# Rotary queries of two heads in one PSUM tile, with the halves swapped by DMA, in a two-layer hybrid attention kernel

## The diff under test

- The 64 swapped columns per head leave w_uq (3072 to 2304 elements a partition). A rotary tile now holds the 64 rotary features of two heads: 4 rotary tiles a layer instead of 8, of 3 matmuls each.
- ScalarE copies the tile in fp32 to SBUF (`qraw`). SyncE's queue swaps the halves of 32 partitions with four DMAs of 64 KB into `qswap`. VectorE then multiplies `qraw` by cos and `qswap` by sin on 128 partitions and adds them, one set of three instructions for a pair of heads and a half of the tokens.
- `place_ropes` puts that VectorE step some tiles behind its rotary tile: after 56 matmuls' worth of tiles in layer 0, after 42 in layer 1.
- The result holds heads 2p and 2p+1 in the lower and upper 64 partitions of qrT[2p]; two DMAs cross it over into qrT[2p+1].
- The table of cos and sin grows from 128x1024 to 128x2048 fp32 (0.5 to 1 MB). To make room, the pooling weights of layer 0 move into the part of wq that w_uq no longer fills.

```diff
         h, half = i // 4, i // 2 % 2
-        prep.append(("qn" if i % 2 == 0 else "qr", h, half))
+        if i % 2 == 0:
+            prep.append(("qn", h, half))
+        elif h % 2 == 0:
+            prep.append(("qr", h // 2, half))
...
+    return place_ropes(l, out + [("mod",) + p for p in pieces])
+
+
+TILE_WORK = {"win": 8, "px": 8, "qn": 3, "qr": 3, "kn": 2, "v": 2, "pool": 3, "pooly": 1, "mod": 1}
+
+
+def place_ropes(l, steps):
+
+    out, due = [], []
+    for s in steps:
+        out.append(s)
+        due = [(left - TILE_WORK.get(s[0], 0), name) for left, name in due]
+        while due and due[0][0] <= 0:
+            out.append(due.pop(0)[1])
+        if s[0] == "qr":
+            due.append((56 if l == 0 else 42, ("rope",) + s[1:]))
+    return out + [name for _, name in due]
+
+
+
+QUERIES_LAST = (("qn", 3, 1), ("qr", 1, 1))
...
-    din("maskb", (128, 24)); din("cs", (128, T)); din("poolA", (128, 2176))
+    din("maskb", (128, 24)); din("cs", (128, 2 * T)); din("poolA", (128, 2176))
...
-    din("w_in", (DEPTH, 128, 8 * IN_W)); din("g_qT", (128, DEPTH, 3)); din("w_uq", (DEPTH, 128, 3072))
+    din("w_in", (DEPTH, 128, 8 * IN_W)); din("g_qT", (128, DEPTH, 3)); din("w_uq", (DEPTH, 128, 2304))
...
-        pwblk = [sb("pwblk%d" % i, (128, 2, 128), BF) for i in range(DEPTH)]
...
-        cs = sb("cs_s", (128, T), F32)
+        cs = sb("cs_s", (128, 2 * T), F32)
         wq = sb("wq", (128, 3, 1024), BF)
         wkv = sb("wkv", (128, 2, 1024), BF)
+        pwblk = [wq[:, 2, 768:1024].rearrange("p (c n) -> p c n", c=2), sb("pwblk1", (128, 2, 128), BF)[:, :, :]]
...
+        cosT, sinT = cs[:, 0:T], cs[:, T:2 * T]
...
+        wqk = wq[:, :, :].rearrange("p a b -> p (a b)")[:, 0:2304].rearrange("p (k n) -> p k n", k=3)
+        qraw = [work[:, W_ROPE:W_ROPE + 512], work[:, W_SQ + 1536:W_SQ + 2048]]
+        qswap = [work[:, W_ROPE + 512:W_ROPE + 1024], work[:, W_SQ + 2048:W_SQ + 2560]]
...
-                        ins = e.matmul(psG[b], wq[:, k, c0:c0 + 128], sqs[:, k, hsl(half)], start=(k == 0), stop=(k == 2))
+                        ins = e.matmul(psG[b], wqk[:, k, c0:c0 + 128], sqs[:, k, hsl(half)], start=(k == 0), stop=(k == 2))
...
+                    other = copied != (h % 2 == 1)
                     for s, v in at("pe", free_of["S", l, u, c], ("ctxk", l) if c == 0 else ("kr bf", l, c - 1),
                                    ("kr both", l, c - 1) if c and copied else None,
-                                   ("qr both" if copied else "qr out", l, h, t // 4)):
-                        e.wait_ge(s, v)
-                    ins = e.matmul(psG[banks.of["S", l, u, c]], qrT[h][rows, t * 128:(t + 1) * 128],
+                                   ("qr both" if other else "qr out", l, h // 2, t // 4)):
+                        e.wait_ge(s, v)
+                    ins = e.matmul(psG[banks.of["S", l, u, c]], qrT[h // 2 * 2 + other][rows, t * 128:(t + 1) * 128],
...
+                    elif step[0] == "qr":
+                        _, pair, half = step
+                        name, n = ("qr", l, pair, half), 2 * pair + half
+
+                        for s, v in at("act", name, ("qr out", l, 0, half) if pair else None,
+                                       *((("kr out", l, 1), ("mix", l - 1, 3, 1) if l else None) if n == 0 else
+                                         (("nkv", l, 0), ("nkv", l, 1)) if n == 1 else ())):
+                            e.wait_ge(s, v)
+                        e.activation(out=qraw[half], in_=psG[banks.of[name]], func=AF.Copy).then_inc(
+                            sig("a_qr", ("free", name), ("qraw", l, pair, half)), 1)
...
-                               ("pool", l, 1, 1), ("qr", l, 3, 1), ("st", l, 0)):
+                               ("pool", l, 1, 1), ("qn", l, 3, 1), ("qr", l, 1, 1), ("qr out", l, 1, 1), ("st", l, 0)):
...
+            def rope_queries(l, pair, half):
+
+                raw, swap, made = qraw[half], qswap[half], ("qr out", l, pair, half)
+                for s, v in at("dve", ("qraw", l, pair, half), ("qswap", l, pair, half), "cs"):
+                    e.wait_ge(s, v)
+                e.tensor_tensor(out=raw, in0=raw, in1=cosT[:, hsl(half)], op=ALU.mult).then_inc(
+                    sig("d_rope", made + ("a",)), 1)
+                e.tensor_tensor(out=swap, in0=swap, in1=sinT[:, hsl(half)], op=ALU.mult).then_inc(
+                    sig("d_rope", made + ("b",)), 1)
+                for s, v in at("dve", made + ("a",), made + ("b",), ("S", l - 1, NU - 1) if l else None):
+                    e.wait_ge(s, v)
+                e.tensor_tensor(out=qrT[2 * pair][:, hsl(half)], in0=raw, in1=swap, op=ALU.add).then_inc(
+                    sig("d_rope", made), 1)
...
-                else:
-                    _, h, half = tile
-                    for s, v in at("dve", ("S", l - 1, NU - 1) if l else None):
-                        e.wait_ge(s, v)
-                    rope(name, half, qrT[h][0:64, hsl(half)], ("qr out", l, h, half))
...
+                    elif step[0] == "rope":
+                        rope_queries(l, *step[1:])
...
-                e.dma_start(out=wq[:, :, :].rearrange("p k n -> p (k n)"), in_=dr["w_uq"][l]).then_inc(
+                e.dma_start(out=wq[:, :, :].rearrange("p k n -> p (k n)")[:, 0:2304], in_=dr["w_uq"][l]).then_inc(
...
+                def swap_halves(pair, half):
+
+                    for s, v in at("sp", ("qraw", l, pair, half)):
+                        e.wait_ge(s, v)
+                    for r in range(0, 128, 64):
+                        for a, b in ((r, r + 32), (r + 32, r)):
+                            e.dma_start(out=qswap[half][a:a + 32, :], in_=qraw[half][b:b + 32, :]).then_inc(
+                                sig("qswap%d" % half, ("qswap", l, pair, half), by=16), 16)
+
+                def queries_both(pair, half):
+
+                    for s, v in at("sp", ("qr out", l, pair, half)):
+                        e.wait_ge(s, v)
+                    for a, b in ((0, 64), (64, 0)):
+                        e.dma_start(out=qrT[2 * pair + 1][a:a + 64, hsl(half)],
+                                    in_=qrT[2 * pair][b:b + 64, hsl(half)]).then_inc(
+                            sig("qboth%d" % (2 * pair + half), ("qr both", l, pair, half), by=16), 16)
+
+                swap_halves(0, 0)
+                swap_halves(0, 1)
                 for s, v in at("sp", ("kr out", l, 1), ("win", l, 5)):
                     e.wait_ge(s, v)
                 e.dma_start(out=dr["krT_out"][l, :, :], in_=krT).then_inc(sig("kro", ("kro", l), by=16), 16)
@@ -1579,17 +1644,16 @@
                     keys = slice(512 + half * 512, 1024 + half * 512)
                     e.dma_start(out=krall[64:128, keys], in_=krall[0:64, keys]).then_inc(
                         sig("kboth%d" % half, ("kr both", l, half), by=16), 16)
-                for h in range(4):
-                    for half in range(2):
-                        for s, v in at("sp", ("qr out", l, h, half)):
-                            e.wait_ge(s, v)
-                        e.dma_start(out=qrT[h][64:128, hsl(half)], in_=qrT[h][0:64, hsl(half)]).then_inc(
-                            sig("qboth%d" % (2 * h + half), ("qr both", l, h, half), by=16), 16)
+                for half in range(2):
+                    queries_both(0, half)
+                    swap_halves(1, half)
+                for half in range(2):
+                    queries_both(1, half)
...
-                                   ("Ofull", l, p - 4) if p > 3 else ("qr", l, 3, 1) if p > 2 else
+                                   ("Ofull", l, p - 4) if p > 3 else ("pooly", l, 1, 1) if p > 2 else
...
-    cs[0:32] = cos.T
-    cs[32:64] = cos.T
-    cs[64:96] = -sin.T
-    cs[96:128] = sin.T
-    return cs
+    return np.concatenate([np.tile(cos.T, (4, 1)), np.tile(np.concatenate([-sin.T, sin.T]), (2, 1))], axis=1)
...
-        cols += list(range(r, r + 64)) + list(range(r + 32, r + 64)) + list(range(r, r + 32))
+        cols += list(range(r, r + 64))
```

More of the change, by code:

```diff
@@ L145, in stage_steps @@
                 out.append(("mod",) + pieces.pop(0))
-    return out + [("mod",) + p for p in pieces]
-QUERIES_LAST = (("qr", 3, 1),)
+    return place_ropes(l, out + [("mod",) + p for p in pieces])
[11 more added lines that the diff above has]
+QUERIES_LAST = (("qn", 3, 1), ("qr", 1, 1))
 TILE_STEPS = ("win", "px", "v", "pool", "pooly", "kn", "qn", "qr", "mod")
@@ L889, in reciprocals @@
             def reciprocals(l, p):
-                for s, v in at("act", ("R", l, p), ("gateR", l, p - 2) if p > 1 else ("qr out", l, 3, 1)):
+                for s, v in at("act", ("R", l, p), ("gateR", l, p - 2) if p > 1 else ("qr out", l, 1, 1)):
                     e.wait_ge(s, v)
@@ L1023, in rope @@
                 roped.append(made)
-                for out1, rows, name in ((ropeA, slice(0, 64), "a"), (ropeB, slice(64, 128), "b")):
+                for out1, rows, table, name in ((ropeA, slice(0, 64), cosT, "a"), (ropeB, slice(64, 128), sinT, "b")):
```

(17 more changed lines are left out.)

## The computation

```python
u = h @ w_in                                   # h: modulated RMSNorm of x, (tokens, 1024)
q = (rmsnorm(cq, g_q) @ w_uq).reshape(B, L, 4, 192)      # per head: 128 plain + 64 rotary
q_nope, q_rope = q[..., :128], q[..., 128:]
x1, x2 = x[..., :32], x[..., 32:]              # apply_rope, on q_rope and on kr
rope(x) = concatenate([x1 * cos - x2 * sin, x2 * cos + x1 * sin])
s = (q_nope @ k_nope.T + q_rope @ k_rope.T) * 192 ** -0.5
o = softmax(s) @ v
y = x + gate * (concat([silu(g_mla) * o, silu(g_pool) * pool, silu(g_conv) * conv]) @ w_out)
```

## The kernel as it stood

| | |
|---|---|
| time, median of 3 runs | 467.04 us (466.14 to 467.38) |
| profiled execution | 466.06 us, span 464.5 us on its slowest core |
| TensorE busy | 424.1 us (91%), 2996 matmuls |
| VectorE busy | 317.4 us (68%) |
| ScalarE busy | 248.5 us (53%) |
| GpSimd busy | 98.4 us (21%) |
| chain that ended last, by engine | TensorE 60%, ScalarE 14%, VectorE 9%, issue 9%, DMA 6% |
| granted TensorE clock, mean of each core | 0.979 to 0.985 |

### Profiler output for the unedited kernel

The page is one execution under the profiler, slowest core; times in us unless marked ns, Lnnn a source line. Parts: engine busy times, 40 slices in busy tenths (PEclk is TensorE's granted clock), DMA queues, the critical chain, the costliest instruction groups (busy, mean ns, idle before and its releaser), DMA issues.

```text
span 464.5 us, 9281 instructions; the slowest of 8 cores (462.5 to 464.5 us)
## 1 busy us (share of the span) xinstructions
PE 424.1 (91%) x2996; PEld 224.6 (48%) x2996; DVE 317.4 (68%) x515; ACT 248.5 (53%) x385; POOL 98.4 (21%) x195
## 2 busy tenths in 40 slices
PE   0659999999999899999999899999999899999992
PEld 0224454645454355555544344744443455556582
DVE  2347507858766999996446616648866999995477
ACT  0710029451327888895346867131328988883452
POOL 0740020421624022222402000000504122222000
PEclk9969999999999999999999999999999999999998
DMA  7999999999599999999497974174493999999037
GB/s 197 231 169 170 173 184 160 168 166 199 92 163 161 144 191 209 185 189 192 84 159 135 151 138 80 26 190 66 73 162 55 170 193 187 201 187 155 1 117 247
DMA packets 120495, 71.07 MB, mean 153 GB/s; under 512 B 104576, under 2 KB 108672, under 8 KB 118784
## 3 DMA queue, kind: packets, MB, share of 16 engines
q0 software_dynamic: 11760, 32.38, 43.4%
q1 hardware_dynamic: 108256, 38.05, 41.7%
q10 hardware_dynamic: 432, 0.04, 0.1%
HBM read 69.54 MB, written 6.82 MB: 164 GB/s over the span
## 4 chain that ended last, share of the span: by engine, by line
PE 60%; ACT 14%; DVE 9%; issue 9%; DMA 6%; SPq 0%; POOL 0%; DVEq 0%; ACTq 0%; POOLq 0%
PE psS L490 20%; ACT work L886 8%; PE psS L674 8%; PE psO L490 5%; DVE work L1221 3%; DMA work<-w_mod 3%; PE psS L568 3%; PE psO L661 3%; PE psS L614 3%; DMA xT_s<-xT 2%; ACT hT L886 2%; PE psS L431 2%; PE psS L534 2%; PE psS L628 2%; PE psS L346 2%
## 5 line engine op out<-in xcount | busy, mean ns | idle before, releaser
L1221 DVE CUSTOM_DVE_ANT_1 work<-psS,maskb_s 128x1536 f32<-128x1536 f32 x64 | 112.0, 1752 | 11.2 <-PE psS L614 5.6
L490 PE MATMUL psS<-hT,ring 128*128 128x512 bf16 x440 | 104.1, 383 | 1.6 <-ACT hT L806 1.2
L886 ACT ACTIVATE work<-work,lowest 128x1536 bf16<-128x1536 f32 x52 | 81.7, 1571 | 10.9 <-DVE lowest L1221 10.4
L490 PEld LDWEIGHTS psS<-hT,ring 128*128 128x128 bf16 x440 | 42.4, 99 | 52.8 <-issue 5.7
L614 PE MATMUL psS<-knT,qnT 128*128 128x512 bf16 x192 | 51.9, 380 | 1.0 <-DVE lowest L1221 1.0
L674 PE MATMUL psS<-mixT,ring 128*128 128x512 bf16 x184 | 41.3, 379 | 0.0
L628 PE MATMUL psS<-krall,qrT 64*128 64x512 bf16 x192 | 34.2, 380 | 6.7 <-DVE lowest L1221 6.7
L661 PE MATMUL psO<-work,hT 128*128 128x256 bf16 x288 | 35.4, 273 | 0.8 <-ACT work L893 0.8
L843 ACT ACTIVATE mixT<-psS,bias 128x512 bf16<-128x512 f32 x13 | 8.4, 690 | 50.0 <-DVE bias L982 41.9
L1464 POOL TENSOR_TENSOR work<-work,mixT 128x256 f32<-128x256 f32 x32 | 21.5, 671 | 57.5 <-ACT work L893 51.5
L1246 DVE SCALAR_TENSOR_TENSOR xT_s<-psS,modT,xT_s 128x512 f32<-128x512 f32 x23 | 17.3, 751 | 22.7 <-PE psS L674 22.6
(11 more groups left out here) (198 smaller groups left out, 680.0 us busy)
## 6 DMA issues: line engine op xcount, KB each, us to landing
ring<-w_in POOLq DMA_DIRECT2D x9, 1024.0 KB, 16.3
work<-w_mod POOLq DMA_DIRECT2D x27, 256.0 KB, 10.3
xT_s<-xT SPq DMA_DIRECT2D x8, 512.0 KB, 10.5
ring<-w_out POOLq DMA_DIRECT2D x4, 1024.0 KB, 11.2
mslot<-w_mod POOLq DMA_DIRECT2D x13, 256.0 KB, 12.8
ring<-w_in POOLq DMA_DIRECT2D x4, 512.0 KB, 11.7
ckvT_out<-work SPq DMA_DIRECT2D x4, 512.0 KB, 4.9
yT<-xT_s SPq DMA_DIRECT2D x4, 512.0 KB, 3.6
```

The costliest lines, as they stand in the source:

```text
L490: ins = e.matmul(psG[b], slot[:, k * w + off:k * w + off + 128], hT[:, k, hsl(half)], start=(k == 0), stop=(k == 7))
L886: e.activation(out=prob[u % 5], in_=ssb[u % 2], func=AF.Exp, scale=-1.0, bias=lowest[:, u % 4:u % 4 + 1], accum_out=sums[:, u % 4:u % 4 + ...
L1221: e.tensor_tensor_reduce(out=ssb[u % 2].rearrange("p (a b) -> p a b", a=6), in0=psS[u % 2][:, :].rearrange("p (a b) -> p a b", a=6), in1=m ...
```

## Measured

| | before | after |
|---|---|---|
| median | 467.04 us | 464.99 us |
| span of the profiled execution, slowest core | 464.5 us | 463.5 us |
| TensorE busy | 424.1 us, 2996 matmuls | 418.0 us, 2972 matmuls |
| VectorE busy | 317.4 us | 297.2 us |
| ScalarE busy | 248.5 us | 252.6 us |

A forecast was written before the change was run, and what follows sets the result against it. The prediction took TensorE as the bound in the two projection stages: 467.0 - 9.1 (24 query matmuls gone) + 0.3 (a late swap and the larger table) = 458.2 us, range 456.8 to 461.0.

The forecast's parts named there:

- TensorE bounds the two projection stages: Projection stages: TensorE busy for all 38 us of 110 to 148 and all 52 us of 290 to 342.
- the price of a matmul: Query tiles: 12 matmuls a layer go at 0.378 us each, 4.5 us a layer, 9.1 us over both.
- whatever leaves TensorE's order shortens the stage in full: Both projection stages: removed query matmuls had no idle time ahead, so all 9.1 us come off.
- the latency of the swap is hidden: Before the rope: swap mostly landed within about 21 and 16 us; 0.3 us allowed for lateness and larger table.
- The strongest way to a loss: Rope: swap DMAs land serially, 29 us; TensorE stalls about 8 and 13 us, about 479 us; slower 0.03.
- VectorE's relief: Rope instructions: eight sets of three leave, four on 128 partitions come; about 8 us a layer freed, off the path.
- The larger table of cos and sin: At the start: its cost shares the 0.3 us allowance with a late swap.

## Afterwards

### Why the forecast had the direction right and the size wrong

**The main cause of the small gain.** Removing 24 matmuls is worth about 5 us (4.4 measured), not 9, and about half of that was given back by the PSUM bank rotation. With four rotary tiles fewer a layer, the first two value tiles of each stage fell on the banks of the last two cb tiles (w_in tiles for the gate of the convolution), made 2 or 3 tiles earlier and copied out by VectorE between convolution steps of 1.28 us. With only the bank numbers shifted by four, the kernel took 0.9913 of the time before instead of 0.9968 on the same chip: 0.0055 x 466.8 = 2.6 us. The two 95% intervals (0.9893 to 0.9933 and 0.9952 to 0.9984) do not touch. Forcing the same clash on the kernel before cost it 0.7%, 3.2 us (2.1 to 4.2).

**Right: TensorE bounds the two projection stages.** The forecast took TensorE as what sets the length of these stages. It was busy for all of 290 to 342 us before, and leaving 24 matmuls out of the kernel before, with all its tiles, evictions and copies, shortened the run to 0.9906, by 4.4 us (3.3 to 5.5).

**Wrong, the first step that failed: the price of a matmul.** The sum took 24 x 0.378 = 9.1 us, from the mean duration of a group. That duration runs from a matmul's start to its end, while the next has begun. The chain of waits has six query matmuls in 1.29 us and eight of w_in in 1.73 us, 0.215 to 0.216 us each, so the term was 24 x 0.216 = 5.2 us. The trace that the forecast used held both figures. The group's own row also gave it away, with 36 matmuls busy for 9.2 us where 36 x 0.378 is 13.6. The Trainium skill, in "TensorE: Matmul & The Clock Gate" under "Back-to-back issue gap", gives two figures for 512 columns: about 216 ns as the gap of isolated matmuls at 2.4 GHz, and about 131 ns for each matmul in a stream of weight loads and matmuls. This trace, which is such a stream at full granted clock, shows 0.216 us, so the first figure fits it and the second does not.

**Wrong, the second step: that whatever leaves TensorE's order shortens the stage in full.** The forecast took the removed time off the stage one for one. TensorE had no wait for VectorE at the end of the stages before, but its tiles are also tied to each other by the eight banks. The forecast costed instructions and never asked which bank each later tile gets once four tiles a layer are gone. The change kept 0.7 us of the 2.5 us that 12 matmuls are worth in layer 1 (168.2 to 167.5 us, where leaving only the matmuls out gives 165.7). The trace shows 1.6 us of new waits for the cb copies there, on every core. With the banks shifted layer 1 took 166.2 us, and the waits fell to about 0.5 us.

**Right, but with less room than forecast: the latency of the swap is hidden.** The forecast gave the swap 21 and 16 us in the two layers, the 56 and 42 matmuls between a rotary tile and its products at 0.378 us each. At 0.216 us that is 12 and 9 us, so the wrong price stood here too. It did no harm, partly by luck, because the swap DMAs were faster than the 7.2 us (13.6 at worst) that the forecast took from the old copies: 3.4 to 5.0 us at the median by core, 11.6 at worst. VectorE waited for one once a core, for 1.3 to 5.2 us, and no wait of TensorE named it. The strongest way to a loss, TensorE stalled for 8 and 13 us by late swaps, did not happen.

**Right in kind, small in effect: VectorE's relief.** Its busy time fell by 20.2 us, against the 16 that the forecast gave. No run isolates what this was worth. The nearest one took four cb copies off VectorE in the kernel before and gained 0.3% (0.1 to 0.5). At the end of the stages what counted was where two copies stand in VectorE's order. Moving the convolution steps of the kernel after behind these copies cut the wait for the banks to 0.5 us and still lost, at 1.0005 of the time before: GpSimd's gate came later, and VectorE's first score block of layer 1 waited 3.7 us for it.

**The balance.** 5.2 us from 24 matmuls less 1.4 and 1.6 us of waits in the two stages leaves 2.2 us; measured were 1.8 us by the ratio (1.3 to 2.4) and 2.05 by the medians. These are the waits of seven of the eight cores. With the banks shifted, 5.2 less the 0.3 and 0.5 us of waits that stay leaves 4.4 us; measured were 0.0087 x 466.8 = 4.1 us.

**What stays open.** The larger table of cos and sin was not run by itself. The first query matmul began at 86.5 to 91.4 us after and at 87.2 to 90.0 us before, too wide a scatter to see a cost below a microsecond. VectorE did wait 1.6 to 2.4 us for this table on three of eight cores after and on none before, ahead of the first query matmul. In layer 0's stage TensorE also waited for a DMA of w_mod, on three cores of the kernel after for 0.4 to 1.4 us and on some cores of most variants for 0.2 to 2.0 us, but on none of the kernel before. On the slowest core after it waited 1.9 us for VectorE's copies of the px tiles (the pooling input) and only 0.7 us for the cb copies there. How much of the total hangs on these waits wasn't isolated.

### What to carry to other kernels

Price an instruction that leaves a busy pipelined engine by its spacing in the chain of waits (the length of a run over its count), not by the mean duration of its group. When the number of tiles that share a ring of buffers changes, write down for each later tile how many tiles ago its buffer was last used and who frees it; a rotation that is reset at a fixed step can silently turn a distance of seven into two. Before moving an engine's work out of the way, follow who reads its result next.

### What the runs showed of the hardware

On the slowest core after, a DMA of 64 KB between partitions landed 3.4 us after its issue at the median, and the four of a swap were issued some 0.6 us apart, so they were under way together. In the same kernel and on the same core the copies of 64 KB into qrT took 6.2 us at the median and 11.2 at worst. The forecast's losing case had the four of a swap land one after another, in 4 x 7.2 = 29 us. The first products on this core began 12.1 us after the copy that precedes the swap (96.55 to 108.67 us), after a wait of 1.3 us for the swap.

TensorE made 128x512 matmuls in a dense stream every 0.216 us at full granted clock, while the profile gives each 0.376 to 0.379 us. Where a value tile waited for a PSUM bank, it started 0.14 to 0.15 us behind the end of the copy that freed it.
